# Two half-size units at a time in the last phase of a two-layer hybrid backbone

### What is the reference?

```python
for l in range(DEPTH):
    hx = modulate(x, g_norm_mix[l], mod_x[0], mod_x[1])
    ...
    yx, yc = token_mixer(hx, hc, not last, ...)
    x = x + mod_x[2] * yx
    x = x + mod_x[5] * swiglu(modulate(x, g_norm_ffn[l], mod_x[3], mod_x[4]), ...)
    if not last:
        ...   # the same for the context tokens
return rmsnorm(x, g_final)

# the part of token_mixer that the last phase computes (h_mlstm and y_s5 come from recurrent scans)
y_a = hm * jax.nn.sigmoid(o_raw)
y_b = spatial_gating(jax.nn.gelu(su), jax.nn.gelu(sv), g_sgu, w_sgu, b_sgu)
y_d = cb * conv_fn(cc * cx, w_sconv)
gates = jax.nn.sigmoid(gate_raw.reshape(bsz, t, N_BRANCH, D_MODEL))
merged = (gates[:, :, 0] * (y_a @ w_up_mlstm) + gates[:, :, 1] * (y_b @ w_up_sgu)
          + gates[:, :, 2] * (y_s5 @ w_up_s5) + gates[:, :, 3] * (y_d @ w_up_sconv))
return merged @ w_out
```

### What was edited?

Units have 256 tokens, so there are 17 in the first layer and 16 in the second, and each loads all weights. A unit is a generator that yields after small steps ("y") and at the end of each of six stages ("S"). Two sets of unit buffers alternate. A driver weaves the last three stages of one unit (gates and merge; output projection and second norm; SwiGLU) step by step with the first three stages of the next one (loads, norm and S5 sum; projections and GLU; convolution and mixers). The scratch buffers of the norm are shared, there are 6 weight buffers in place of 5, squares in the mixer go from POOL to ACT, and the products and the merge's additions from POOL to DVE.

```diff
+            N3 = 256; NC3 = 2
+            sqt = cv.f(KT * N3, "p (a b) -> p a b", a=KT); rs = cv.f(N3)
+            slabs3 = [cv.b(SLABF) for _ in range(6)]
...
+            sets = [alloc_set("A"), alloc_set("B")]
...
+                def norm3(scale_fn, shift_fn, extra_r, dst, dkey):
+                    tt("pool", sqt, xt, xt, ALU.mult, [K_("xt")], ["sqt3"])
+                    ps = PS()
+                    for k in range(KT):
+                        mm(ps[:, 0:NT], ones, sqt[:, k, :], k == 0, k == KT - 1, [cst, "sqt3"], [ps])
+                    act(rs, ps[:, 0:NT], AF.Sqrt, [ps], ["rs3"], bias=EPS, scale=1.0 / D)
+                    recip(rs, rs, ["rs3"], ["rs3"])
...
+                dma(xt, src_of[seg][:, t0:t0 + NT].rearrange("(k p) t -> p k t", p=128), [], [K_("xt")])
...
+                yield "y"
+                norm3(lambda k: lcs[:, sg, 0, k:k + 1], lambda k: modv[:, k, sg:sg + 1], [lcs, modv], hT, K_("hT"))
+                yield "y"
...
-                    tt("pool", hn, hdir, hdir, ALU.mult, ["hdir"], ["hn"])
+                    act(hn, hdir, AF.Square, [K_("hdir")], [K_("hn")])
...
                             if b < 3:
-                                tt("pool", tmpB, tmpB, tmpA, ALU.add, ["tmpA", "tmpB"], ["tmpB"])
+                                tt("dve", tmpB, tmpB, tmpA, ALU.add, [K_("tmpA"), K_("tmpB")], [K_("tmpB")])
                             else:
-                                tt("pool", merged[:, jd, :], tmpB, tmpA, ALU.add, ["tmpA", "tmpB"], ["merged"])
+                                tt("dve", merged[:, jd, :], tmpB, tmpA, ALU.add, [K_("tmpA"), K_("tmpB")], [K_("merged")])
+                        yield "y"
+                yield "S"
...
                 else:
-                    dma(dst_of[seg][:, t0:t0 + NT].rearrange("(k p) t -> p k t", p=128), xt, ["xt"], [("x2", seg, u)])
+                    dma(dst_of[seg][:, t0:t0 + NT].rearrange("(k p) t -> p k t", p=128), xt, [K_("xt")], [("x2", seg, u)])
+                yield "S"
+
+            units = ([] if is_last else [("ctx", 0)]) + [("lat", u) for u in range(T // N3)]
+            gens = [unit_gen(seg, u, sets[i % 2]) for i, (seg, u) in enumerate(units)]
...
+            def weave(ga, gb):
+                da = db = False
+                while not (da and db):
+                    if not da:
+                        da = next(ga) == "S"
+                    if not db:
+                        db = next(gb) == "S"
+            for _ in range(3):
+                to_stage(gens[0])
+            for i in range(len(gens)):
+                A = gens[i]
+                Bn = gens[i + 1] if i + 1 < len(gens) else None
+                for _ in range(3):
+                    if Bn is None:
+                        to_stage(A)
+                    else:
+                        weave(A, Bn)
```

More of the change, by code:

```diff
@@ L711, in phase3, with alloc_set @@
             w_l = wb["win"][l]
[L712 to L720, removed]
+            def alloc_set(tag):
+                S = {"tag": tag}
+                S["xt"] = cv.f(KT * N3, "p (a b) -> p a b", a=KT); S["hT"] = cv.b(KT * N3, "p (a b) -> p a b", a=KT)
+                S["merged"] = cv.b(KT * N3, "p (a b) -> p a b", a=KT)
+                S["tmpA"] = cv.f(N3); S["tmpB"] = cv.f(N3)
+                S["sigo"] = cv.f(NC3 * 512, "p (c e) -> p c e", c=NC3); S["vg"] = cv.f(NC3 * 512, "p (c e) -> p c e", c=NC3)
+                for n in ("gsu", "cb", "cc", "yd"):
+                    S[n] = cv.f(4 * N3, "p (a b) -> p a b", a=4)
+                for n in ("ydb", "yaT", "ybT"):
+                    S[n] = cv.b(4 * N3, "p (a b) -> p a b", a=4)
+                S["ysum"] = cv.f(3 * N3, "p (a b) -> p a b", a=3); S["ys5T"] = cv.b(3 * N3, "p (a b) -> p a b", a=3); S["uT"] = cv.f(3 * N3, "p (a b) -> p a b", a=3)
+                S["a_t"] = cv.b(FT * N3, "p (a b) -> p a b", a=FT)
+                S["hdir"] = cv.f(512); S["hbt"] = cv.f(512); S["hn"] = cv.f(512)
+                S["ycb"] = cv.f(3 * N3, "p (a b) -> p a b", a=3); S["sm4"] = cv.f(8)
+                return S
@@ new lines, in phase3, with lslab, unit_gen @@
+            sets = [alloc_set("A"), alloc_set("B")]
+            srr = [0]
+            def lslab(w_ap, nk):
+                i = srr[0] % 6
+                srr[0] += 1
+                key = "s3slab%d" % i
+                v = slabs3[i][:, 0:nk * 128].rearrange("p (k c) -> p k c", k=nk)
+                dma(v, w_ap, [], [key])
+                return v, key
+            def unit_gen(seg, u, S):
+                NT = N3
+                tg = S["tag"]
+                K_ = lambda n: tg + n
+                xt, hT, merged, tmpA, tmpB = S["xt"], S["hT"], S["merged"], S["tmpA"], S["tmpB"]
+                sigo, vg, gsu, cb, cc, yd, ydb = S["sigo"], S["vg"], S["gsu"], S["cb"], S["cc"], S["yd"], S["ydb"]
+                yaT, ybT, ysum, ys5T, uT, a_t = S["yaT"], S["ybT"], S["ysum"], S["ys5T"], S["uT"], S["a_t"]
+                hdir, hbt, hn, ycb, sm4 = S["hdir"], S["hbt"], S["hn"], S["ycb"], S["sm4"]
@@ L721, in phase3 @@
                 sg = 1 if seg == "ctx" else 0
-                t0 = u * NTF
+                t0 = u * NT
                 rowlen = NT if seg == "ctx" else 64
[L724 to L743, removed]
-                    tt("pool", hn, hdir, hdir, ALU.mult, ["hdir"], ["hn"])
[L745 to L769, removed]
@@ L770, in phase3 @@
-                tt("dve", ysum, ysum, ycb, ALU.add, ["ysum", "ycb"], ["ysum"])
-                for j in range(3):
-                    stt("dve", ysum[:, j, :], uT[:, j, :], s5d[:, j:j + 1], ysum[:, j, :], ALU.mult, ALU.add, ["uT", s5d, "ysum"], ["ysum"])
-                act(ysum, ysum, AF.Gelu_apprx_tanh, ["ysum"], ["ysum"])
+                def norm3(scale_fn, shift_fn, extra_r, dst, dkey):
[5 more added lines that the diff above has]
+                    recip(rs, rs, ["rs3"], ["rs3"])
+                    tt("dve", sqt, xt, rs.unsqueeze(1).to_broadcast([128, KT, NT]), ALU.mult, [K_("xt"), "rs3"], ["sqt3"])
+                    for k in range(KT):
+                        sh = shift_fn(k)
+                        if sh is None:
+                            act(dst[:, k, :], sqt[:, k, :], AF.Identity, ["sqt3"] + extra_r, [dkey], scale=scale_fn(k))
+                        else:
+                            act(dst[:, k, :], sqt[:, k, :], AF.Identity, ["sqt3"] + extra_r, [dkey], bias=sh, scale=scale_fn(k))
@@ new lines, in pfm, with ptm @@
+                def pfm(c0, ntiles, evac):
+                    for j in range(ntiles):
+                        v, s_ = lslab(w_l[:, c0 + j], KT)
+                        ps = PS()
+                        for k in range(KT):
+                            mm(ps[:, 0:NT], v[:, k, :], hT[:, k, :], k == 0, k == KT - 1, [s_, K_("hT")], [ps])
+                        evac(j, ps)
+                        yield "y"
+                def ptm(c0, ntiles, evac):
+                    for j in range(ntiles):
+                        v, s_ = lslab(w_l[:, c0 + j], KT)
+                        for c in range(NC3):
+                            ps = PS()
+                            for k in range(KT):
+                                mm(ps[:, 0:128], hT[:, k, c * 128:(c + 1) * 128], v[:, k, :], k == 0, k == KT - 1, [s_, K_("hT")], [ps])
+                            evac(j, c, ps)
+                        yield "y"
@@ new lines, in unit_gen @@
+                dma(xt, src_of[seg][:, t0:t0 + NT].rearrange("(k p) t -> p k t", p=128), [], [K_("xt")])
+                dma(uT, ud[seg][:, :, t0:t0 + NT], [], [K_("uT")])
+                dma(ysum, yd_[(0, seg)][:, :, t0:t0 + NT], [], [K_("ysum")])
+                dma(ycb, yd_[(1, seg)][:, :, t0:t0 + NT], [], [K_("ycb")])
+                yield "y"
+                norm3(lambda k: lcs[:, sg, 0, k:k + 1], lambda k: modv[:, k, sg:sg + 1], [lcs, modv], hT, K_("hT"))
+                yield "y"
+                tt("dve", ysum, ysum, ycb, ALU.add, [K_("ysum"), K_("ycb")], [K_("ysum")])
@@ new lines, in unit_gen @@
+                for j in range(3):
+                    stt("dve", ysum[:, j, :], uT[:, j, :], s5d[:, j:j + 1], ysum[:, j, :], ALU.mult, ALU.add, [K_("uT"), s5d, K_("ysum")], [K_("ysum")])
+                act(ysum, ysum, AF.Gelu_apprx_tanh, [K_("ysum")], [K_("ysum")])
+                yield "S"
+                yield from ptm(TO, 4, lambda j, c, ps: act(sigo[:, c, j * 128:(j + 1) * 128], ps[:, 0:128], AF.Sigmoid, [ps], [K_("sigo")]))
+                yield from ptm(TSV, 4, lambda j, c, ps: act(vg[:, c, j * 128:(j + 1) * 128], ps[:, 0:128], AF.Gelu_apprx_tanh, [ps], [K_("vg")]))
@@ new lines, in unit_gen @@
+                    act(tmpA, ps[:, 0:NT], AF.Sigmoid, [ps, bglu], [K_("tmpA")], bias=bglu[:, j:j + 1])
+                    tt("dve", ys5T[:, j, :], ysum[:, j, :], tmpA, ALU.mult, [K_("ysum"), K_("tmpA")], [K_("ys5T")])
+                    yield "y"
+                yield "S"
+                conv3(yd, cc, wsconv, 0, rowlen, [K_("cc"), wsconv], [K_("yd")], NT)
```

(72 more changed lines are left out.)

54 lines of the change are left out of this document (24 added, 30 removed).

### What did one profiled run look like?

The page is one execution under the profiler, slowest core; times in us unless marked ns, Lnnn a source line. Parts: engine busy times, 40 slices in busy tenths (PEclk is TensorE's granted clock), DMA queues, the critical chain, the costliest instruction groups (busy, mean ns, idle before and its releaser), DMA issues.

```text
span 18352.6 us, 163815 instructions; the slowest of 4 cores (18304.0 to 18352.6 us)
## 1 busy us (share of the span) xinstructions
PE 9182.7 (50%) x49522; PEld 6064.0 (33%) x49522; DVE 7698.3 (42%) x11167; ACT 3660.9 (20%) x6783; POOL 1445.9 (8%) x837
## 2 busy tenths in 40 slices
PE   1213344444334666666673334454433366666666
PEld 1211144444334333333333113444433333333333
DVE  0201178888774222222222116888877522222222
ACT  0012222222222111111211222222222211111111
POOL 0000000000000111111110000000000011111111
PEclk9976667767667888888875666777666688877888
DMA  9552211110002333333332221111100133333333
GB/s 110 87 89 72 74 53 40 40 44 30 9 11 83 113 105 107 110 107 102 102 105 69 75 76 58 40 41 40 36 10 11 39 99 101 102 100 97 99 102 90
DMA packets 1037912, 1320.41 MB, mean 72 GB/s; under 512 B 100480, under 2 KB 589824, under 8 KB 1032064
## 3 DMA queue, kind: packets, MB, share of 16 engines
q1 hardware_dynamic: 1031328, 1225.52, 22.1%
q0 software_dynamic: 5728, 84.41, 4.2%
HBM read 1229.67 MB, written 248.81 MB: 81 GB/s over the span
## 4 chain that ended last, share of the span: by engine, by line
PE 41%; DVE 28%; issue 8%; DMA 7%; ACT 6%; POOL 5%; another core or an unknown queue 4%; DVEq 1%; SPq 0%; ACTq 0%; POOLq 0%
PE pb L265 41%; DVE sb_ARENA L250 17%; ACT sb_ARENA L262 5%; DVE sb_ARENA L662 5%; POOL sb_ARENA L250 4%; DVE sb_ARENA L259 3%; DMA sb_ARENA<-wb_win 2%; DVE sb_ARENA L271 2%; DVE sb_ARENA L274 1%; DMA sb_ARENA<-wmod 1%; DMA sb_ARENA<-xs 1%; DMA sb_ARENA<-xT 1%; ACT L262 1%; DVEq L141 1%
## 5 line engine op out<-in xcount | busy, mean ns | idle before, releaser
L265 PE MATMUL pb<-sb_ARENA 128*128 128x512 bf16 (+4 forms) x44314 | 7765.6, 341 | 5340.5 <-DVE sb_ARENA L250 2451.0
L265 PEld LDWEIGHTS pb<-sb_ARENA 128*128 128x128 bf16 (+1 forms) x44314 | 5088.9, 155 | 8068.1 <-issue 5943.4
L250 DVE TENSOR_TENSOR sb_ARENA<-sb_ARENA 128x1024 f32<-128x1024 f32 (+5 forms) x3870 | 3783.5, 996 | 1175.5 <-ACT sb_ARENA L262 850.2
L262 ACT ACTIVATE sb_ARENA<-pb 128x512 f32<-128x512 f32 (+2 forms) x4422 | 2155.3, 504 | 6384.5 <-PE pb L265 5337.6
L250 POOL TENSOR_TENSOR sb_ARENA<-sb_ARENA 128x512 f32<-128x512 f32 (+4 forms) x749 | 1328.0, 1774 | 14434.5 <-DMA sb_ARENA<-xs 4076.5
L265 PE MATMUL pb<-sb_ARENA,sb_cst 128*128 128x512 f32 (+2 forms) x1776 | 842.0, 623 | 2530.6 <-POOL sb_ARENA L250 1619.1
L250 DVE TENSOR_TENSOR sb_ARENA<-sb_ARENA,pb 128x512 f32<-128x512 f32 (+4 forms) x1122 | 683.3, 609 | 3155.3 <-PE pb L265 2964.2
L262 ACT ACTIVATE sb_ARENA<-sb_ARENA 128x512 f32<-128x512 f32 (+4 forms) x1417 | 716.6, 512 | 3257.9 <-DVE sb_ARENA L662 1794.0
L265 PEld LDWEIGHTS pb<-sb_ARENA,sb_cst 128*128 128x128 f32 x1776 | 390.5, 255 | 2894.6 <-issue 2891.1
L274 DVE RECIPROCAL sb_ARENA<-sb_ARENA 128x4 f32<-128x4 f32 (+3 forms) x328 | 241.6, 736 | 2305.1 <-ACT sb_ARENA L262 2290.6
L262 ACT ACT_TABLE_LOAD x184 | 236.1, 1283 | 4062.6 <-PE pb L265 2393.1
(11 more groups left out here) (61 smaller groups left out, 2089.1 us busy)
## 6 DMA issues: line engine op xcount, KB each, us to landing
sb_ARENA<-wb_win SPq DMA_DIRECT2D x1240, 256.0 KB, 3.0
sb_ARENA<-wb_wfg SPq DMA_DIRECT2D x374, 256.0 KB, 2.7
sb_ARENA<-wb_wfu SPq DMA_DIRECT2D x374, 256.0 KB, 2.7
sb_ARENA<-wb_wfd SPq DMA_DIRECT2D x272, 352.0 KB, 3.1
sb_ARENA<-wmod SPq DMA_DIRECT2D x96, 512.0 KB, 4.0
wb_win<-win POOLq DMA_DIRECT2D x18, 2048.0 KB, 97.1
sb_ARENA<-wb_wout SPq DMA_DIRECT2D x136, 256.0 KB, 2.6
sb_ARENA<-xT SPq DMA_DIRECT2D x16, 2048.0 KB, 9.7
```

Of the source, the lines that this page charges most:

```text
L250: P.op(eng, lambda e: e.tensor_tensor(out, a, b, op), reads=r, writes=w)
L262: P.op("act", lambda e: e.activation(out, in_, func, bias=bias, scale=scale), reads=r, writes=w)
L265: P.op("pe", lambda e: e.matmul(ps, lhsT, rhs, start=start, stop=stop), reads=r, writes=w)
```

### How long did it take before?

| | us |
|---|---|
| time, median of 2 runs | 18,849.49 (18,769.58 to 18,929.41) |
| the profiled execution's own time | 18,354.11 |
| its span on the slowest core | 18,352.6 |
| PE busy | 9,182.7 (50%) |
| DVE busy | 7,698.3 (42%) |
| ACT busy | 3,660.9 (20%) |
| POOL busy | 1,445.9 (8%) |
| HBM read | 1,229.67 MB |

### What was predicted before the run?

Serial work around norms and in the mixer was taken to leave TensorE idle a third of the third phases. 33 x 198 + 100 = 6,630 us, 1,070 less, took 18,849 us to about 17,750, range 16,950 to 18,400.

### Faster or slower?

Change in run time: +2.7%.

The changed kernel took 18,966.51 us (median of 11 runs, 18,800.78 to 19,053.55), the kernel before, run beside it, 18,764.66 us (10 runs, 18,340.47 to 19,111.27). The ratio, taken over the executions that came within 1.5% of their kernel's fastest, is 1.027, with a 95% interval of 1.0193 to 1.0347; the two medians alone stand at 1.011. So the change is slower, and whether by more than 2% is open. At like clock, 0.72, they are 18,733 and 19,054 us, so the change loses there too, by 321 us.

A forecast was written before the change was run, and what follows sets the result against it.

The forecast's parts named there:

- PE has idle time to be filled: Third phases: PE busy 2,570 of 3,882 and 2,475 of 3,817 us; pipelining removes the serial work behind the missing third.
- A half-size unit without overlap takes 258 us: Third phases: an unpipelined 256-token unit costs 258 us, read from the context unit's stages, norm through SwiGLU.
- the 8,514 of the sum: Third phases: 33 units of 258 us without overlap, against 7,699 us spent now, a loss of some 800 us.
- the sum's 100 us for filling and the final norm: Third phases: 100 us added once to 33 x 198 us, giving 6,630 us.
- Overlap hides 62 us of a unit: Per unit of the third phases: 35 us off the mixer's 55, and 15 and 12 off the two norm stretches.
- 7 come back: Per unit: 7 us added for mixer stalls of PE, norm squares before their matmuls, and the store holding up weight loads.
- DMA is no wall: Weight loading, done twice with 256-token units: DMA's busiest stretch shows a share of only 0.78 at 243 GB/s.
- the additions on DVE help: Per unit of the third phases: merge additions on DVE and the sixth weight buffer take 5 us more off.
- The strongest way to the other side: Third phases: in-order queues lock units together, 250 us each, phases 8,350, kernel 19,500 us; slower by over 2%: 0.05.
- The base of the forecast: Whole kernel: 18,849 us, from which 1,070 us saved in the third phases give about 17,750 us.

### Why was the prediction wrong?

**The main cause.** Half-size units cost more than the rest of the change returned. Half-size units alone, in the kernel before, took the two third phases from 7,699 to 9,318 us, 1,619 more. The second buffer set, the sixth weight buffer and the work moved off POOL took back 457 us, and the weave 551, which leaves the 8,310 us of the changed kernel. The weave returned so little because of its order, on engines that work in program order: whole chains of one unit were issued as one step, and the other unit's work stood behind them. With the same matmuls, vector operations and transfers in another order (the norm's and the mixer's chains cut into small steps, larger gate steps between them, the inputs loaded a weave earlier into a third stream buffer), the two phases went from 8,310 to 7,089 us and the kernel from 18,967 to 17,747 us. PE's busy time did not change (5,790 and 5,798 us), its idle time halved (2,520 to 1,291 us).

**PE has idle time to be filled: right.** PE was busy 5,045 of 7,699 us before, and the reordered weave did fill half of what was left idle.

**A half-size unit without overlap takes 258 us, from the context unit in the trace of before: too small.** With 256-token units alone in the kernel before, a unit took 272 us in the first layer and 293 in the second, 9,318 us in all against the 8,514 of the sum. The stages that were added up left out the ends of a unit (its store, the loads that wait for it, the square before the first norm's matmuls) and the final norm of the second layer. That is 800 us of the error of 1,680 in the phases (8,310 against 6,630), of which the sum's 100 us for filling and the final norm cover a part.

**Overlap hides 62 us of a unit (mixer 35, first norm 15, second norm 12), and 7 come back: the step that failed.** This term put 55 us per unit, 1,815 in all, on the weave; it earned 551 us over the phases, 17 per unit (390 us between runs at like clock). The difference of some 1,260 us is the largest part of the error. The changed kernel run without its weave stands 27.3 us around the first norm, 16.6 around the second and 28.0 in the mixer of one unit; woven it stands 29.0, 10.7 and 21.6. Some 10 us of these 72 are hidden, not 55, and 61 are left, where the sum had named the same stalls and put 7 us on what came back. One reading was too large from the start: the first norm's stretch, 20 us with 6.65 us of PE work, holds no 15 us to hide. Over the phases the weave took the waits for the norm's square on POOL from 840 to 201 us, but the waits for weight slabs rose from 237 to 821. Three things stand in the way:

- *The mixer.* Between the links of its chain lay one SwiGLU step, and PE, which issues in order, reached the transposes before their operands (waits of 545 us in both phases). With its stage cut into 26 small steps and nothing else changed but the place of one reduction, the wait was 125 us and the kernel 338 us faster.
- *The norms.* Their chain went out whole, and ACT could not pass on to the other unit's activations, so PE waited for it (672 us). With the norms alone cut into steps it waited 255 us, and the kernel was 475 us faster. The Trainium skill, "TensorE: Matmul & The Clock Gate", section "Architectural detail: the array is 16× 32×32, not 1× 128×128", says that ACT and DVE take their queues strictly in order; the trace agrees for ACT, where the activation of a group of matmuls that ended at 7255.76 came at 7262.86, behind a norm's eight scalings of 5.45 us.
- *The unit's ends.* SP waits there for the last update before it stores, the next stream tile waits for the store, and the weights come after 2 MB of inputs (slab waits of 821 us). With the store and the loads moved by a step the slab waits were 683 us and the kernel took 18,945 us, 22 less (109 at like clock), since the load still needed the buffer of the store; a third buffer and loads a weave earlier, run only together with the other two, left 228 us. What these loads are worth alone is not shown.

**DMA is no wall, and the additions on DVE help: right, and the second more than thought.** The reordered weave moved 208 GB/s where the changed kernel moved 178. The sixth slab and the work moved off POOL, together with the second buffer set, earned 457 us, 14 per unit and not 5, which is some 290 us more than the sum had and goes against the two errors above; which of the three did it was not tried, and at like clock they earned 750 us.

**PE's own work had no term of its own, apart from the 258 us.** It rose by 745 us. Half-size units alone, at the same clock, made 507 of it. Of the other 238 us, 207 lie in the second layer's phase, where the granted clock was 0.75 against 0.81. The changed kernel's profile shows stretches at a granted clock of 0.81, and bursts at half clock behind its stalls (12 matmuls in 2.72 us, 227 ns each, against 106 ns in a full stretch).

**The strongest way to the other side was named and was the one that came**, queues that lock the two units together at 250 us per unit; 8,310 / 33 is 252. That the number fits so well is in part luck: it is the 258 us less 8, where half-size units alone took 282 on average and 30 came off. It was given too little chance, 5%, since nothing in the sum had asked in which order the woven steps reach each engine.

**The base of the forecast was another execution.** The phases were read in an execution of 18,354 us, and what they gain or lose was taken from a median of 18,849. Taken from 18,354 us, the way to the other side comes to 19,005 us, near the 18,957 of the changed kernel's profiled execution, and the forecast to some 17,290. So the 17,747 us of the reordered kernel, close as they are to the forecast of 17,750, do not bear out the sum: its phases took 7,089 us, not 6,630.

### What carries over to other kernels?

Weaving two units pays in full only where the steps are cut at the hops from one engine to another, and where what is put between two links lasts as long as the link; here coarse steps earned 551 us and the finer order another 1,221, because an in-order engine had traded one wait for another. Before a unit is halved to make room for a second buffer set, run the halved unit alone: here that bill was 1,619 us, and it set what the overlap had to earn. Look at the loads and stores of a pipelined unit for a buffer of their own as well as for a place in the queue: here the load waited for the store, and the weights for both.

### What did the runs show of the hardware?

The granted clock holds a third value between its two levels of 1.2 and 2.4 GHz, 0.50 and 1.00 of full speed. A burst behind a stall and two full stretches of the changed kernel on the same core, in the windows view:

```profile
7230.00:7232.00 2.00, 1.84 (x9) 1.35 (x10) 0.00 (x0) 0.00 (x0) 0.00 (x0) 0.50 0.68 155
7210.00:7220.00 10.00, 10.00 (x94) 8.96 (x92) 1.94 (x4) 0.00 (x0) 0.00 (x0) 1.00 0.92 295
16633.00:16639.00 6.00, 6.00 (x48) 4.97 (x46) 1.17 (x3) 1.15 (x3) 0.00 (x0) 0.81 0.81 259
```

At 1.00 a matmul of 256 columns takes 106 ns, at 0.81 it takes 125. Long stretches lie at one or the other, and not the same ones on every core: in the first layer's phase cores 0 and 1 had a mean of 0.76 and 0.77 and cores 2 and 3 of 0.83, in the second 0.82 and 0.83 against 0.75. The Trainium skill, "TensorE: Matmul & The Clock Gate", section "Seeing it yourself", names a state of 13/16 of the clock, for the whole die at once, beside the two of its table; 0.81 agrees with it, but the means above differ between cores of one die. What brings it on was not tried here.
